# One projection unit moved from behind the first chunk's state to in front of the last level of the triangular inverse

### What is the reference?

```python
z = einsum('btd,de->bte', rms_norm(x) * norm_w, w_in)      # 2048 -> 8384 columns
# half A, 16 heads x 64: RWKV-7 time mixing, per token
#   S = S*w_t + (S a_t) b_t^T + v_t k_t^T ;  y_t = S r_t
y_r, S_T = rwkv7_branch(zs_mix, g_r, S0, ...)
# half B, 16 heads x 64: three dilated windows of attention, merged by softmax weight
o_att = dilated_attention(q, k, v) * silu(g_a)
y = x + concat(y_r, o_att) @ w_out
```

### What does the change do?

```diff
-BEHIND_A = {"lora": 4, "kk": 3, "tail": 5, "bonus": 4, "vec": 4, "g11": 1, "g21": 1, "tokb": 2, "nn23": 4, "dx2b": 2, "dx4b": 2,
+BEHIND_A = {"lora": 4, "kk": 3, "tail": 5, "bonus": 4, "vec": 4, "g11": 1, "g21": 1, "tokb": 2, "nn23": 4, "dx2b": 2, "dx4b": 2, "dx5b": 1,
             "qt6b": 1, "dx6b": 1,
-            "rhs0": 1, **{f"u{c}": 1 for c in range(NC)}, **{f"s{c}": 4 for c in range(NC - 1)}, f"s{NC - 1}": 1,
+            "rhs0": 1, **{f"u{c}": 1 for c in range(NC)}, "s0": 3, "s1": 4, "s2": 4, "s3": 1,
             f"y{NC - 1}": 2, "st": 2, "mean": 3}
```

### What does the profiler show before the change?

The page is one execution under the profiler, slowest core; times in us unless marked ns, Lnnn a source line. Parts: engine busy times, 40 slices in busy tenths (PEclk is TensorE's granted clock), DMA queues, the critical chain, the costliest instruction groups (busy, mean ns, idle before and its releaser), DMA issues.

```text
span 1474.7 us, 34095 instructions
## 1 busy us (share of the span) xinstructions
PE 1427.3 (97%) x14542; PEld 1338.9 (91%) x14542; DVE 693.7 (47%) x1471; ACT 518.4 (35%) x880; POOL 579.7 (39%) x740
## 2 busy tenths in 40 slices
PE   5999999999999999999999999999999999799998
PEld 4998899999999899999999999989999889699998
DVE  7117474664857557475664435343353444500000
ACT  6233242422514233242322544434444343322221
POOL 6453241422424134241422434444344443954442
PEclk8999999999999999999999999999999999999999
DMA  5333131311313113131221853746537375345361
GB/s 198 84 86 93 42 87 36 81 54 45 89 38 82 46 45 103 26 95 44 74 58 38 204 130 94 166 93 145 128 95 165 92 171 127 129 130 161 99 165 45
DMA packets 252085, 143.08 MB, mean 97 GB/s; under 512 B 12109, under 2 KB 245006, under 8 KB 251406
## 3 DMA queue, kind: packets, MB, share of 16 engines
q1 hardware_dynamic: 228316, 125.90, 33.8%
q10 hardware_dynamic: 23618, 15.00, 3.5%
HBM read 125.36 MB, written 15.45 MB: 95 GB/s over the span
## 4 chain that ended last, share of the span: by engine, by line
PE 85%; DVE 3%; POOL 2%; ACT 1%; issue 1%; DMA 1%; SPq 0%; DVEq 0%; ACTq 0%; POOLq 0%
PE acc L483 59%; PE head_banks L930 2%; PE head_banks L872 2%; PE head_banks L935 2%; PE head_banks L920 2%; PE head_banks L1103 1%; PE head_banks L1123 1%; PE head_banks L1023 1%; POOL XL L765 1%; PE head_banks L1116 1%; PE head_banks L1012 1%; PE head_banks L1072 1%; PE head_banks L839 1%; PE head_banks L992 1%; PE head_banks L887 1%
## 5 line engine op out<-in xcount | busy, mean ns | idle before, releaser
L466 POOL TENSOR_TENSOR WL<-WR,WH 128x256 fp32r<-128x256 f32 (+1 forms) x656 | 507.6, 806 | 861.0 <-ACT WH L456 840.9
L483 PE MATMUL acc<-XH,WH 128*128 128x260 f32 (+1 forms) x2624 | 572.8, 300 | 9.6 <-POOL WL L466 6.3
L483 PE MATMUL acc<-XH,WL 128*128 128x260 f32 (+1 forms) x2624 | 531.5, 284 | 0.0
L483 PE MATMUL acc<-XL,WH 128*128 128x260 f32 (+1 forms) x2624 | 530.7, 284 | 0.0
L483 PEld LDWEIGHTS acc<-XH,WH 128*128 128x128 f32 (+1 forms) x2624 | 407.3, 190 | 40.3 <-issue 28.3
L483 PEld LDWEIGHTS acc<-XL,WH 128*128 128x128 f32 (+1 forms) x2624 | 407.4, 190 | 0.0
L483 PEld LDWEIGHTS acc<-XH,WL 128*128 128x128 f32 (+1 forms) x2624 | 406.8, 189 | 0.0
L456 ACT ACTIVATE WH<-WR 128x1024 fp32r<-128x1024 f32 (+1 forms) x164 | 171.4, 1047 | 121.5 <-PE acc L483 114.6
L491 ACT ACTIVATE AREN<-acc 128x520 f32<-128x520 f32 (+1 forms) x82 | 49.5, 603 | 363.4 <-PE acc L483 353.9
L1980 DVE TENSOR_TENSOR AREN<-head_banks,AREN 128x512 f32<-128x512 f32 x16 | 11.1, 691 | 169.2 <-PE head_banks L1174 169.2
L1494 ACT ACTIVATE AREN<-head_banks 128x128 f32<-128x128 f32 (+3 forms) x64 | 28.1, 439 | 96.5 <-PE head_banks L1116 96.1
(11 more groups left out here) (248 smaller groups left out, 1681.8 us busy)
## 6 DMA issues: line engine op xcount, KB each, us to landing
WR<-in_w_in SPq DMA_DIRECT2D x128, 512.0 KB, 4.1
WR<-in_w_out SPq DMA_DIRECT2D x32, 512.0 KB, 6.8
out<-AREN ACTq DMA_DIRECT2D x32, 256.0 KB, 3.3
AREN<-in_cache_k_win SPq DMA_DIRECT2D x16, 384.0 KB, 8.2
AREN<-in_cache_v_win SPq DMA_DIRECT2D x16, 384.0 KB, 9.3
mix_scratch<-AREN ACTq DMA_DIRECT2D x16, 260.0 KB, 4.5
AREN<-in_x_prompt SPq DMA_DIRECT2D x4, 1024.0 KB, 7.6
AREN<-in_cache_k_win SPq DMA_DIRECT2D x8, 512.0 KB, 7.1
```

The costliest lines, as they stand in the source:

```text
L466: rest = pool.tensor_tensor(WL[:, place, j:j + 2, 0:M], WR[:, k % 4, j:j + 2, 0:M], WH[:, place, j:j + 2, 0:M].bitcast(F32), ALU.subtract)
L483: mm = pe.matmul(acc[0:M, hf, 0:HT], w[:, (4 * g + k) % 3, j, 0:M], x[:, kt, hf * HT:(hf + 1) * HT], start=(kt == 0 and n == 0), stop=(kt ...
```

### How fast was the old version?

| what | value |
|---|---|
| time, median of 3 (lowest to highest) | 1481.55 us (1479.43 to 1484.66) |
| the profiled execution's own time | 1476.49 us |
| its span in the trace | 1474.7 us |
| mean granted TensorE clock | 0.986 |
| TensorE matmuls busy | 1427.3 us (97%) |
| VectorE, ScalarE, GpSimd busy | 693.7, 518.4, 579.7 us |
| chain that ended last: TensorE | 85%, of it L483 (the units) 59% |

### What happened to the run time?

The edit saved 1.2% of the run time.

| what | before | after |
|---|---|---|
| time, median (lowest to highest) | 1482.12 us (1479.43 to 1484.66) | 1464.06 us (1462.21 to 1464.35) |
| ratio after / before | | 0.9876, 95% interval 0.9856 to 0.9895 |
| the profiled execution's own time, its span | 1476.49, 1474.7 us | 1464.24, 1462.4 us |
| mean granted TensorE clock in it | 0.986 | 0.993 |

The kernel is 18.1 us (1.2%) faster. The medians are of four executions; the first three of before gave 1481.55. The profiled execution of before was quicker than all four, so the two traces differ by only 12.3 us of span.

What follows compares the result with a forecast made beforehand. Half A was taken as bound by TensorE, idling almost nowhere except at the entry to the last level. From 1481.55 us, 5.6 for the waits and 12 for the clock were subtracted: 1464 us, range 1460 to 1477.

Steps and rivals of the forecast that it cites:

- both effects: Entry to the last level in half A: covered waits for VectorE, 5.6 us, and a TensorE clock kept up, 12 us.
- The unit covers both waits of the last level's first products (`qt6`) for VectorE, but for 0.15 us a pair: 5.6 us.: Entry to the last level: moved unit runs during VectorE's level 5 negations, saving 0.7 us a pair, 5.6 over eight.
- Nothing is lost at the first state.: Where the unit is taken away: VectorE has the first state ready at 255.01; with three units `rhs1` starts at about 256.6.
- The clock stays up in most pairs, 12 us.: Just behind the last level's waits: a dense unit amid tiny products keeps the clock up, regaining 12 of 13.7 us.
- the first pair's escape: First pair, same wait but no clock fall: taken to show the stretch of tiny products and idle time is near the border.

### Why was the prediction right?

The prediction was 1464 us (1460 to 1477), and 1464.06 us was measured, against 1482.12 before. The direction and both effects were right; the size of one term was not, and another term that was not in the sum made up for it.

**The main cause.** The change puts 0.72 us of dense projection work into the place of half A where TensorE idled longest, the entry to the last level of the triangular inverse. Two things follow. At full clock the stretch from level 5 to the second chunk's first step takes 90.05 us over eight pairs instead of 95.6: 5.5 us. And the granted clock no longer falls to 0.50 (from 2.4 to 1.2 GHz) behind that stretch, which it did in 7 of 8 pairs: 9.4 us in the profiled executions. The larger part is the clock.

**"The unit covers both waits of the last level's first products (`qt6`) for VectorE, but for 0.15 us a pair: 5.6 us."** Right: 5.5 us. The waits were 6.9 us in all, and the profile after the change lists none. About 0.2 us a pair is still there, in front of the second half of `qt6` as forecast, hidden in a row that the profile shows as busy: `qt6` takes 0.92 us in one row, 16 products of the same size one step later 0.68. VectorE's last negation ends 3.01 us behind the start of level 5 before (242.81 to 245.82 us, second pair) and after (242.55 to 245.56), so the second half cannot start earlier in either kernel; the unit runs within that time, and the 0.7 us that it took behind the first state are saved. The first product of level 5 and the last negation before, second pair:

```profile
242.81 0.69 PE L944 MATMUL head_banks<-AREN 32*32 32x32 f32 x32
...
245.54 0.28 DVE L1770 TENSOR_SCALAR AREN<-head_banks 32x128 f32<-32x128 f32 x1
```

**"Nothing is lost at the first state."** Right. VectorE had the state ready at 255.01 us, and four units ran until 257.34; with three, the first matmul of the next chunk starts without a wait in the trace. The place from which a unit is taken is not indifferent: with the same unit taken from behind the last step of the pair, the kernel took 1465.3 us, and a later step, the one that transposes the sampling vectors, waited 2.9 us in all instead of 0.5.

**"The clock stays up in most pairs, 12 us."** The effect came, and the clock stays up in all eight; what brings it about was only half right (see below). The term was mis-sized. I took each microsecond at half clock as half a microsecond lost: 13.7 us. But in most pairs whose clock is lowered it took 10.79 us from `qt6a` to `rhs1` where the undisturbed one took 9.65, so it lost 1.14 us and not 1.7; all seven lost 9.4 us. Not all of the work is paced by the clock alone: one row of projection matmuls starts 0.43 us after the one before it at half clock and 0.24 us at full, a factor of 1.8 and not 2 (before, second pair, start and us):

```profile
251.98 0.64 PE L483 MATMUL acc<-XL,WH 128*128 128x260 f32 x2
252.41 0.61 PE L483 MATMUL acc<-XH,WL 128*128 128x260 f32 x2
...
254.70 0.41 PE L483 MATMUL acc<-XL,WH 128*128 128x260 f32 x2
254.94 0.41 PE L483 MATMUL acc<-XH,WL 128*128 128x260 f32 x2
```

And at full clock the first chunk's `rhs` waits some 0.17 us for VectorE in each pair of these two traces, which in a lowered pair it does not. These explain a part of the difference; the rest I did not trace.

**How the total still came out.** The profiled execution of before lost less clock than most. In 23 timed executions of it the granted clock ran from 0.980 (1485.75 us) to 0.987 (1475.75 us), median 0.983; the four of the changed kernel show 0.993 to 0.996. That is 1481 x 0.017 - 1464 x 0.0055 = 17 us of lost clock less, worth 17 x 9.4 / 13.7 = 11.7 us if the exchange found in the trace holds for all of it, an estimate. With the 5.5 us of the wait this makes 17.2, and 18.1 was measured. My 12 us for the clock were thus near what an ordinary execution regains, but by a sum that ended there by luck: too much for each fall, too few falls. The changed kernel's profiled execution also has two falls in half B (1.9 us lost there) where that of before has none. The profiles of all five other kernels that I ran have one or two as well, so that here the execution of before is probably the exception and the change not the cause; no trace of its other executions is there to show it.

**What keeps the clock up.** I had said that it is the dense unit, in a stretch of tiny products. The runs show that this is half of it. With 32 small products in the gap and no unit moved, the clock still fell in 2 of 5 pairs that had no more idle time than the changed kernel, though there the stretch of small products is also 1.1 us longer (1488 us in all, with 1 to 2 us stops in the first three pairs that the profile does not explain). With the unit in place and VectorE made late, so that TensorE waited 0.55 us a pair again, it fell in 3 of 8 (1475.8 us). With the unit inside level 5, and the waits at 0.52 us a pair, in 3 of 8 (1469.8 us). With the unit ahead of level 5, in 5 of 8 (1477.0 us). Only where the unit fills the gap and the gap is gone did it fall in none of 16 pairs (the changed kernel, and the one that takes the unit from behind the pair's last step), and the granted clock of their eight timed executions is 0.993 to 0.996 against 0.980 to 0.987 of before. The change does both with one move.

I had also read from the first pair's escape that the stretch of small products is near a border. More than the stretch decides: with the unit ahead of level 5 the clock falls in pairs 1, 3, 5, 7 and 8 and not in 2, 4 and 6, although instructions and idle time are alike (0.71 to 0.74 us), and every lowered stretch of the seven traces stands at 0.50, none at a level between that and 1.00. The Trainium skill's page "TensorE: Matmul & The Clock Gate" (Part 1, What's actually happening) says that a hardware monitor lowers the engine's clock to half by how busy it has been of late, on a timer that runs free of the kernel's start. The traces agree: two levels, and like stretches of one execution that fare differently.

**What stays open.** The share of idle time and of small products in each fall is not separated: the counts of 3 and 5 of 8 are too small, the pairs of one execution are not independent of one another, and no run has both the changed kernel's idle time and its length of small products without the dense unit. Nor is it shown why the executions of before differ by 10 us among themselves, beyond the granted clock that goes with it.

### What carries over to other kernels?

Look at the granted clock just behind the sparse stretches and short waits of an otherwise full TensorE: two waits of 0.4 us a pair cost 5.5 us by themselves and, with the small products around them, 9.4 us more by the clock. Where independent dense work is at hand, put one piece of it right into such a gap, and take it from a place where the engine it used to wait for has long been done. Price a lowered clock by a disturbed and an undisturbed instance of the same stretch, not by half of its length, and look at the clocks of several executions before trusting one profile. Where a wait is gone from the list, compare the time of the row with that of an equal row elsewhere (0.92 against 0.68 us here): a short wait can hide inside it.

### What did the runs show of the hardware that I had not expected?

- Behind a stretch filled with 32x32 products, with 0.23 us of idle time shown, the clock stood at 0.50 for 6.8 us (the kernel with 32 small products more, fourth pair); nearly full busy time in the profile is no guard.
- A microsecond of lost clock (time at half clock, counted by half) cost 0.69 us (9.4 of 13.7) where matmuls of several sizes and steps that read other engines' results follow one another.
- 32 more 32x32 products in the instruction stream took 1.1 us. In the profiled execution stops of 1.0 to 2.1 us with no releaser came with them in the first three pairs and none in the later five; why is not shown.
